# One gated-attention stage of an encoder: the mask copies first in VectorE's step, and gate logits that meet a mask one step later

### What is the reference?

```
log_a = log_sigmoid(lr @ w_gate + b_gate) / 16            # the gate, per direction
b     = cumsum(log_a, within chunks of 64)
q_in, k_in, k_end = q*exp(b), k*exp(-b), k*exp(b_last - b)
a     = where(lower triangle, q_in @ k_in^T, 0)           # the masked scores
s_next = exp(b_last) * s + k_end^T @ v                    # the state, chunk after chunk
o     = a @ v + q_in @ s
```

### What does the change do?

Two things. The step lists: gate logits whose step is also a mask step move one step on, and softplus, cumulative sum, exponentials and scaling, which were counted from the "in" step, are counted from the logits' step. The turn of the keys, the chunk sums and their copies keep their steps, as do the loads. The loop of VectorE: the mask copies of a step are issued before weight splits, copies of chunk sums and the scaling of keys and queries.

```diff
-    logit_at, turn_at, sum_at = in_step, shifted(in_step, 6), shifted(in_step, 8)
-    soft_at, cum_at, exp_at, scale_at, ktok_at, copy_at = (shifted(in_step, k) for k in (1, 2, 3, 4, 7, 9))
     score_at, o_at, back_at = out_step, shifted(out_step, 2), shifted(out_step, 6)
     mask_at, root_at, norm_at, hi_at, lo_at = (shifted(out_step, k) for k in (1, 3, 4, 7, 8))
+    logit_at = [s + 1 if s in mask_at else s for s in in_step]
+    turn_at, sum_at, ktok_at, copy_at = (shifted(in_step, k) for k in (6, 8, 7, 9))
+    soft_at, cum_at, exp_at, scale_at = (shifted(logit_at, k) for k in (1, 2, 3, 4))
...
+                for j in at(mask_at, n):
+                    mask(j)
                 for m in splits_at(n):
                     split(m)
                 for i in at(copy_at, n):
                     copy_sums(i)
                 for i in at(scale_at, n):
                     scale(i)
-                for j in at(mask_at, n):
-                    mask(j)
                 for j in at(lo_at, n):
                     out_lo(j)
```

### What did one profiled run look like?

One profiled execution on the slowest core, in us unless ns is written; L12 is line 12 of the kernel. 1 busy time (PEld: TensorE's weight loads), 2 busy tenths in 40 slices (PEclk: granted clock), 3 DMA queues, 4 the chain that ended last, 5 costly groups with the idle time before them and its releaser, 6 DMA issues.

```text
span 3124.3 us, 43439 instructions
## 1 busy us (share of the span) xinstructions
PE 2968.1 (95%) x15590; PEld 2526.8 (81%) x15590; DVE 2035.1 (65%) x3370; ACT 1124.8 (36%) x2122; POOL 720.2 (23%) x648
## 2 busy tenths in 40 slices
PE   6999999896899998999999999999999999999997
PEld 4777767674677776878999999999989988888886
DVE  7637745853667766567767567675675748667566
ACT  2247445632334434223434234342332324223221
POOL 0002200002644330132343333433233311000000
PEclk9999999998999999999999999999999999999999
DMA  7889888966977875798898888889889999889874
GB/s 270 318 289 307 269 260 258 283 206 220 282 249 263 253 265 163 256 347 306 285 326 291 297 286 293 302 287 305 265 308 345 350 343 299 258 276 289 263 244 144
DMA packets 481238, 868.40 MB, mean 278 GB/s; under 512 B 40544, under 2 KB 261104, under 8 KB 481024
## 3 DMA queue, kind: packets, MB, share of 16 engines
q1 hardware_dynamic: 353232, 725.08, 69.3%
q10 hardware_dynamic: 111984, 75.97, 8.1%
q0 software_dynamic: 15808, 64.57, 5.7%
HBM read 671.34 MB, written 198.25 MB: 278 GB/s over the span
## 4 chain that ended last, share of the span: by engine, by line
PE 50%; DVE 5%; DMA 3%; issue 1%; ACT 1%; POOL 1%; SPq 0%; ACTq 0%; DVEq 0%; POOLq 0%
PE trunk_ps L76 17%; PE trunk_ps L77 17%; PE trunk_ps L78 16%; DMA shared_ring<-xop 2%; DVE trunk_tt L2582 1%; DVE trunk_tt L2589 1%; DVE trunk_h L2497 0%; DMA shared_spare<-g_s 0%; DMA wop<-trunk_s 0%; PE trunk_ps L2772 0%; DVE trunk_h L2492 0%; POOL trunk_x1t L2152 0%; DVE shared_ring L2539 0%; DVE trunk_h L2479 0%; DVE trunk_stats L2487 0%
## 5 line engine op out<-in xcount | busy, mean ns | idle before, releaser
L76 PE MATMUL trunk_ps<-shared_ring 128*128 128x512 f32 (+2 forms) x1252 | 469.1, 375 | 11.7 <-PEq L1074 5.4
L77 PE MATMUL trunk_ps<-shared_ring 128*128 128x512 f32 (+2 forms) x1252 | 467.3, 373 | 0.0
L78 PE MATMUL trunk_ps<-shared_ring 128*128 128x512 f32 (+2 forms) x1252 | 466.0, 372 | 0.0
L76 PE MATMUL front_acc<-shared_ring 128*128 128x512 f32 x640 | 262.4, 410 | 8.8 <-ACT front_out L580 8.8
L76 PEld LDWEIGHTS trunk_ps<-shared_ring 128*128 128x128 f32 x1252 | 235.6, 188 | 41.3 <-issue 6.9
L78 PEld LDWEIGHTS trunk_ps<-shared_ring 128*128 128x128 f32 x1252 | 236.9, 189 | 27.1
L77 PEld LDWEIGHTS trunk_ps<-shared_ring 128*128 128x128 f32 x1252 | 236.4, 189 | 26.3
L77 PE MATMUL front_acc<-shared_ring 128*128 128x512 f32 x640 | 254.0, 397 | 0.0
L78 PE MATMUL front_acc<-shared_ring 128*128 128x512 f32 x640 | 253.5, 396 | 0.0
L76 PE MATMUL trunk_ps<-shared_ring,trunk_w_more 128*128 128x426 f32 (+1 forms) x648 | 232.8, 359 | 3.6 <-DMA shared_ring<-xop 3.6
L77 PE MATMUL trunk_ps<-shared_ring,trunk_w_more 128*128 128x426 f32 (+1 forms) x648 | 233.3, 360 | 0.0
(11 more groups left out here) (267 smaller groups left out, 6247.9 us busy)
## 6 DMA issues: line engine op xcount, KB each, us to landing
shared_ring<-xt_s SPq DMA_DIRECT2D x280, 512.0 KB, 6.6
shared_ring<-xop SPq DMA_DIRECT2D x312, 426.0 KB, 5.0
shared_ring<-xop SPq DMA_DIRECT2D x168, 428.0 KB, 5.1
shared_spare<-in_w_up SPq DMA_DIRECT2D x198, 256.0 KB, 5.6
shared_ring<-wop SPq DMA_DIRECT2D x46, 512.0 KB, 6.4
wop<-trunk_s ACTq DMA_DIRECT2D x44, 512.0 KB, 5.4
trunk_w_rest<-wop SPq DMA_DIRECT2D x42, 512.0 KB, 6.8
xt_s<-shared_ring SPq DMA_DIRECT2D x40, 512.0 KB, 5.6
```

Source lines behind the costliest of these rows:

```text
L76: pe.matmul(out, lh, rh, start=first, stop=False, skip_group_check=skip)
L77: pe.matmul(out, lh, rl, start=False, stop=False, skip_group_check=skip)
L78: return pe.matmul(out, ll, rh, start=False, stop=last, skip_group_check=skip)
```

### How fast was the old version?

| | |
|---|---|
| time, median of 3 (lowest to highest) | 3125.92 us (3124.97 to 3127.55) |
| the profiled execution | 3126.12 us, span 3124.3 us |
| PE busy | 2968.1 us, 95% |
| VectorE (DVE) busy | 2035.1 us, 65% |
| ScalarE (ACT) busy | 1124.8 us, 36% |
| mean granted TensorE clock | 0.984 of full speed |
| stage of the change | about the first 750 us; its steps 113 to 146 lie at about 460 to 635 us |

### What happened to the run time?

New time over old: 1.0033, so close to no change.

The changed kernel takes 3136.28 us (median of 8, 3134.16 to 3139.5) against 3126.11 us before: ratio 1.0033, 95% interval 1.0024 to 1.0041. It is slower by 10 us, and the prediction said 22 us faster. The profiled execution has a span of 3134.8 us, PE busy 2973.4 us (5.3 us more for the same 15590 matmuls), DVE 2038.8 us, ACT 1127.2 us, mean granted clock 0.981.

A forecast was written before the change was run, and what follows sets the result against it. TensorE was taken to bound the stretch, its matmuls nearly back to back: 16.4 us of waits and 12 us of clock gave at most 28 us (3098 us); less 6 us, 22 us faster: 3104 us, range 3095 to 3115.

The forecast's parts named there:

- The step that failed: Gate chain, one step later: still ends before the keys are turned, 14.7 us there for about 5 us, nothing added.
- I take all 16.4 us away: TensorE's gate logits: their five waits for VectorE's mask copies, 16.4 us in all, were all to go.
- the mask first brings a gain: VectorE: the mask no longer queues behind query scaling, part of removing the logits' 16.4 us of waits.
- The term for the clock: TensorE behind four of five waits: clock granted at 0.51 to 0.73; full clock would save 12 us.
- The strongest other side: Full DMA engines give all back while VectorE, waiting for scores, runs late: about 3135 us; slower given 0.03.
- both ideas behind the gain of 22 us: Dense matmuls between scores and logits, and masks not queued behind scaling: 16.4 us of waits, 12 us of clock.

### Why was the prediction wrong?

The main cause of the slower time: the change moved not only the gate logits but the work that follows them, and this work then stood in a worse place in the queues of two engines. With softplus, cumulation, exponentials and scaling put back to their old steps, and only the logits and the mask order changed, the kernel took 3108.6 us, 0.9935 of before, instead of 3136.3 us. The 28 us between them are what the later chain costs. The profiled executions show the same 28 us by the last dense step (a dense step is one slice of the projection's matmuls): it starts 6.7 us later than before with the whole change, and 21.4 us earlier with the chain put back.

- **The step that failed** was the check that nothing is added on the path. It asked only whether the later chain is still ready for the turn of the keys (their transposition on TensorE), with 14.7 us to spare. That was right: no wait at that turn appears after. But the same engines do other work in between. On ScalarE the softplus moved behind the evictions of the projection (its copies of finished products out of PSUM), which wait for the end of a dense step, and ahead of the squares of the output norm and the key copies. The scores waited 13.0 us for these copies instead of 4.0 us, and the clock behind the two long waits was 0.61 to 0.63. With the softplus alone put back the waits were 4.0 us again and the kernel took 3121.6 us, so this is 15 us of the 28, by medians.
- **The cumulation** is the next part. One step later it put 4.6 us of VectorE directly in front of the mask, which being first in its own step does not help against. Putting it back as well gave 3112.5 us, 9 us less. The remaining 4 us, for exponentials and scaling, are inside the intervals. The profiled executions split it alike without the stage's tail: the last dense step starts 6.7 us later than before after the whole change, 10.3 us earlier with the softplus put back, 19.8 us earlier with the cumulation put back too.
- **"I take all 16.4 us away"**, all the waits of the logits for the masks, was too much: two of the five stayed, with 9.9 us in all, 7.6 us of that in one, behind the late softplus and the cumulation. At the other, 2.3 us, VectorE was busy with state updates right up to the mask.
- **That the mask first brings a gain** was right. Alone it took the waits from 16.4 to 7.0 us and the kernel to 3117.3 us (ratio 0.9962). Inside the changed lists it brought nothing that can be measured (3135.1 us without it, 3136.3 us with it).
- **The term for the clock**, 12 us won at full clock once the waits are gone, was right in kind. It came out with the other sign because the waits were not removed but moved and lengthened. The stretch from step 113 to the last dense step, in the kernel before, after, and with the whole chain put back (from:to, us, busy us of PE, PEld, DVE, ACT and POOL, PEclk, DMA share, GB/s):

```profile
453.00:694.10 241.10, 217.15 (x1239) 167.26 (x1238) 157.34 (x313) 125.64 (x264) 16.18 (x14) 0.94 0.81 257
451.80:700.90 249.10, 221.17 (x1241) 166.24 (x1239) 158.70 (x314) 131.65 (x278) 15.82 (x14) 0.91 0.78 248
452.60:672.70 220.10, 207.53 (x1240) 157.48 (x1238) 160.19 (x314) 126.85 (x266) 19.43 (x14) 0.99 0.88 284
```

  After the change TensorE idled 4.0 us more than before there and, at the lower clock, was busy 4.0 us longer with the same matmuls, so half of the loss in this stretch is clock. With the chain put back it idled 11.4 us less and was busy 9.6 us less, where the prediction had 16.4 and 12 us.
- **The strongest other side** named the DMA engines and VectorE waiting for scores. The figure, 3135 us, was near by luck, for the cause was another: the dense steps did not wait for their input anywhere in the stretch, and the mask first was no loss. When the chain was put back the DMA share over the stretch rose from 0.81 to 0.88, and the time still fell to 3108.6 us.

So both ideas behind the gain of 22 us were sound: without the later chain they gave 17 to 19 us. Open is how much of this is the move of the logits alone; the mask first alone gave about 10 us, and the intervals of the two (0.9918 to 0.9951 and 0.9947 to 0.9977) just overlap. By the last dense step the profiled executions were nearer, 18.7 us earlier than before with the mask first alone against 21.4 us; the mask first alone then lost 8 us of it in the tail of the stage, where its clock was lower.

### What carries over to other kernels?

A step that is moved in a software pipeline has two deadlines: that of its own consumer, and that of all that now queues behind it on the same in-order engine. Before moving a chain, write down for each engine what it will stand behind and ahead of, above all instructions that wait for another engine; work whose inputs are ready early belongs ahead of such a wait, where it fills idle time. Move only the instruction that collides, and leave its followers where they were until the trace asks for more.

### What did the runs show of the hardware?

The tail of the stage, from the last dense step to the next stage, has the same matmuls in all kernels and was granted different clocks. From the kernel before, the mask first alone, and the softplus put back (from:to, us, busy us of PE, PEld, DVE, ACT and POOL, PEclk, DMA share, GB/s):

```profile
696.80:759.10 62.30, 37.95 (x303) 27.21 (x301) 22.29 (x57) 14.49 (x66) 4.32 (x7) 0.86 0.58 194
```

```profile
678.10:748.10 70.00, 47.25 (x302) 33.67 (x301) 22.12 (x58) 14.55 (x66) 4.25 (x7) 0.69 0.52 173
```

```profile
686.50:757.80 71.30, 49.61 (x303) 35.50 (x301) 22.02 (x58) 14.52 (x66) 4.27 (x7) 0.67 0.50 169
```

TensorE there is busy about 60 to 70% of the time, with waits between short groups, and runs at 0.67 to 0.86 of its clock; in the two kernels with the lower clock it took 7.7 and 9.0 us longer than in the kernel before, nearly as much as the 10 us that were to be explained. In these two kernels the tail gave back a good part of what the dense steps had won. Each tail was profiled once. The mean clock of whole executions, which does not tell the tail from the rest, went with the kernel: 0.980 to 0.984 in all fourteen with the mask first alone or the softplus put back, 0.984 to 0.987 in all nine with softplus and cumulation or the whole chain put back. How much of the tail's clock is the work of the edit stays open, and differences of a few us between the kernels above should not be read as the work of an edit alone.

Not every short wait was followed by a lower clock. In the kernel before, a wait of 1.74 us had 0.73 behind it, and one of 1.84 us this:

```profile
554.90:562.90 8.00, 7.97 (x56) 6.17 (x57) 3.41 (x8) 4.82 (x7) 0.00 (x0) 1.00 0.86 254
```

With the whole chain put back, a wait of 2.15 us for state updates was followed by a clock of 1.00 as well. So the waits of TensorE alone do not say what they cost; the clock behind each has to be read.

A change of ScalarE's function table cost about 1.3 us in the softplus of the changed kernel: the activation ahead of it ended at 501.38, the load began at 501.39 and took 1.28 us, and the next activation began at 502.69. The Trainium skill gives about 1.28 us for the load and 2.66 us for a switch with the drain ("ScalarE: Activation LUTs", section "What ACT_TABLE_LOAD costs"). The load agrees; the longer figure does not fit this switch, and the measurement decides.
